# A hybrid conv and DeltaNet layer on eight cores: inverse blocks joined by 32x32 products, gate and score steps moved, sums folded

## Chip, cores, metric

One Trainium2 chip (trn2), one program on all 8 NeuronCores. Each core has the engines TensorE (PE), VectorE (DVE), ScalarE (ACT) and GpSimd (POOL), with SyncE (SP) issuing most transfers; each runs its own instructions in order and they meet through semaphores. The metric is the device time of the slowest core in microseconds (us); lower is better.

## What is computed

One layer, float32, for a prompt of 1024 rows and 8 running streams of 16 rows. Core c computes rows of the prompt up to its own 128, and stream c.

```python
xn   = rmsnorm(x, norm1_g)
b_a, c_a, x_a, qkv, z, beta_raw, a_raw, gate_a, gate_b = split(xn @ w_in)
y_a  = (b_a * causal_conv(c_a * x_a, conv_a_w)) @ w_a_out
q, k, v = split(silu(causal_conv(qkv, conv_qkv_w)))            # q, k scaled to norm 1 per head
g    = -exp(a_log) * softplus(a_raw + dt_bias); beta = sigmoid(beta_raw)
gc   = cumsum(g)                                               # within a chunk
A    = strict_lower(kk * exp(gc_i - gc_j) * beta)              # kk = k @ k.T
sol  = triangular_solve(I + A, [v * beta, k * beta * exp(gc)])
U    = w_v - w_k @ S;  o = (q * exp(gc)) @ S + (q @ k.T * decay) @ U;  S = S * g_last + k_t.T @ U
y_b  = (rmsnorm(o, onorm_g) * silu(z)) @ w_b_out
h    = x + (sigmoid(gate_a) * y_a + sigmoid(gate_b) * y_b) @ w_o
out  = rmsnorm(h + square(relu(rmsnorm(h, norm2_g) @ w_up)) @ w_down, final_g)
```

## The kernel before

The kernel works transposed, features in partitions, on 1040 columns (1024 rows and 16). Precise products split a number into an fp32r part and the rest: `hi*hi + hi*lo + lo*hi`.

**Order.** `plan()` (L172) writes one list of steps by hand; each engine's block walks it and executes what it has for a step, so the list is the order of every engine's queue, and a step that waits holds up all that stands behind it on its engine. Its stages:

- Front: x tiles arrive, ACT makes `x_hi`, DVE `x_lo` (L1315), PE the first three kv units and the gate projection, after a warm-up on zeros (L664).
- kv units (L643): 24 units, n = 3f + g, for the 8 tiles f of k and v and 3 column groups g. DVE evacuates each (L1373), the causal conv is three DVE passes (L1438) behind an ACT tap (`conva`, `conv`), then ACT's tanh and DVE's product (`convo`, L1445). Weights of tile f are split by ACT (`hi`, cast) and DVE (`rest`, `kv_lo`, L1308), and kv unit 3f waits for them. Unit n uses the bank of unit n - 4 and waits until that is evacuated.
- Between them: `gates1` (sums of squares, the row scale by POOL's power), `rows` (the scale broadcast), `turn` (gates turned to rows, L728, ACT's copies L1094), `gates` 0 to 4 (29 small DVE steps, each waiting for the one before, with three ACT functions after part 0 and after part 4's copies), `own` (xn of the core's columns).
- `tick` t (from n = `FIRST_TICK` = 14 on, one a unit): keys of chunk t turned, squared; for chunk t - 1 the decays (L762), scores (L766) and `minus_a` (L1467).
- `solve` 0 to 10: DVE transposes the 32x32 diagonal blocks out of `minus_a` (L1480, once for each 32 partitions) and inverts all of them by 60 small steps (L1489, L1491), then turns them twice (L1494, L1497). POOL's part of `solve` 0 holds a power over 36 columns (L1772). Units of the list `UNITS` (each one weight block of 512 KB, 16 PE records) are taken between the parts: two per part, the first units 0 to 3 being gates (tanh by ACT, L1216), unit 4 the first q, whose evacuation ACT and POOL share (L1229, L1838 to L1852). After unit 18 and unit 20 (`OP_AFTER`) stand the steps `op` 0 and 1, PE's decay and score products of the core's own rows (L878 to L893), with ACT and DVE parts. Unit n < 16 uses one of four banks, later ones one of two.
- Chain, one turn t for each chunk: `e1`, `e2` join pairs of 32x32 inverses to 64x64 (L781, L789), `e3`, `e4` join those to 128x128 (L801, L811), `e5` to `e8` carry the state.
- Then `wo`, 32 `up` and 8 x 4 `dn` units of the MLP, with weights split by ACT (L1203) and DVE or every third POOL (L1595, L1824). In `up`, POOL makes the rest of the hidden rows (L1856), and DVE may not write `hid` again before POOL has read it. At the first `dn` unit PE sums the squares of h over 8 tiles (L1001); after each `dn` tile it adds the squares of the result (L1009, L1010); then the final scale and two output DMAs.

`e1` before, full 128x128 products on masked operands (POOL makes `n1`, `dx`, `dxt` from a mask and a spread of the blocks, three passes of 128x512 for each chunk):

```python
for h in range(H):
    done = mm(ps[:, 2, h * P:(h + 1) * P], n1[:, c % 2, h, :], dxt[:, c % 2, h, :], start=True, stop=True)
```

In the trace each fp32 product is two PE records. A record's duration is its latency; how long PE was held is seen from one start to the next.

Of the kernel before, what the change touches and what calls it, by code (L numbers as in the profile page):

```python
# [25 lines left out]
ALU = mybir.AluOpType  # L26
# [33 lines left out]
C_ID, C_ONE, C_LOW, C_UP, C_BLK_LOW, C_BLK_UP, C_OFF = (n * P for n in range(7))  # L60
C_END = 7 * P
# [59 lines left out]
FIRST_TICK = 14  # L121
OWN_AT = 20
CONVO_AT = 0
REST_AT = 1

N_FOUR = 16
GATES_AT = (8, 9, 10, 11, 13)
# [3 lines left out]
SOLVE_END = 1  # L131
# [13 lines left out]
FIRST_BANKS = (0, 1, 2, 3, 7, 4)  # L145
SSQ_BANK, ROW_BANKS, ROW_REST = 5, (5, 6), (7, 384)
# [3 lines left out]
O_BANK, OT_BANK = (6, 3), (7, 5)  # L150

# [7 lines left out]
def constants():  # L159
    c = np.zeros((P, C_END), np.float32)  # L160
    i, j = np.arange(P)[:, None], np.arange(P)[None, :]
    c[:, C_ID:C_ID + P] = i == j
    c[:, C_ONE:C_ONE + P] = 1
    c[:, C_LOW:C_LOW + P] = j < i
    c[:, C_UP:C_UP + P] = i <= j
    c[:, C_BLK_LOW:C_BLK_LOW + P] = (i // QP == j // QP) & (j <= i)
    c[:, C_BLK_UP:C_BLK_UP + P] = (i // QP == j // QP) & (i <= j)
    c[:, C_OFF:C_OFF + P] = (i // QP % 2 == 1) & (j // QP == i // QP - 1)
    return c


def plan():  # L172
# [13 lines left out]
    for n in range(3 * KV):  # L186
# [3 lines left out]
        if n == 3:  # L190
            steps += [("hi", 2), ("rest", 2), ("gates1", 0)]
        if n == 4:
            steps.append(("rows", 0))
        if n == 5:
            steps += [("turn", 0), ("conva", 0), ("conv", 0), ("hi", 3), ("late", 0), ("rest", 3), ("convo", 0), ("conva", 1)]
        if g == 0 and 1 < f < KV - 1:
            if f > 2:
                steps.append(("hi", f + 1))
        if g == REST_AT and 2 < f < KV - 1:
            steps.append(("rest", f + 1))  # L200
        if g == 1 and f > 1:
            steps.append(("conva", f))
        if n == OWN_AT:
            steps.append(("own", 0))
        if n in GATES_AT:
            steps.append(("gates", GATES_AT.index(n)))
# [8 lines left out]
    assert tick == NCH + 1  # L215
# [38 lines left out]
def build():  # L254
# [57 lines left out]
    blk_low, blk_up, off = (con[:, n:n + P] for n in (C_BLK_LOW, C_BLK_UP, C_OFF))  # L312
# [45 lines left out]
    dec = at("decay", yb + 2 * T4, 2, H, P)  # L358
    ksq = at("k_squares", yb + 6 * T4, H, P)
# [20 lines left out]
    dx, dxt = at("d_inv", xe, 2, H, P), at("d_inv_t", xe + 2 * T4, 2, H, P)  # L380
    n1 = at("n_pairs", xe + 4 * T4, 2, H, P)
    in1 = at("inner1", xe + 6 * T4, 2, H, P)
# [38 lines left out]
    def late(name, *shape, dt=F32):  # L421
# [16 lines left out]
    rr2 = late("mlp_scale", OWN)  # L438
    f_s, f_t = late("f_sum", OWN), late("f_scaled", OWN)
    diag_f = late("diag_f", P)  # L440
    diag_fs = late("diag_fs", SLEN)
# [34 lines left out]
    n1_done, dxt_done, dx_done, e1_done, in1_done, e2_done, t1_done, e3_done, t11_done, e4_done, t_done = (sem(n) for n in (  # L476
        "n1_done", "dxt_done", "dx_done", "e1_done", "in1_done", "e2_done", "t1_done", "e3_done", "t11_done", "e4_done", "t_done"))
# [15 lines left out]
                         "fin_diag", "fin_bc", "y_out", "outs"))  # L493

# [49 lines left out]
    def diagonal(tensor, to, c, a, mask):  # L544


        spread = lambda m: m.rearrange("p (q c) -> p q c", c=QP)[:, None, :, :].to_broadcast([P, H, P // QP, QP])
        return tensor(to[:, c % 2, :, :].rearrange("p h (q c) -> p h q c", c=QP),
                      a[:, H * c:H * c + H, None, :].to_broadcast([P, H, P // QP, QP]), spread(mask), ALU.mult)

    with ps_es, nc.Block() as block:
        @block.sync
        def _(sp):
# [76 lines left out]
            for half in range(2):  # L630
                sp.wait_ge(y_done_f, half + 1)
                sp.dma_start(y_t[:, 4 * half:4 * half + 4, :], yy[:, 4 * half:4 * half + 4, :]).then_inc(outs, 16)
# [3 lines left out]
        def _(pe):  # L636
# [23 lines left out]
            def front_products():  # L660

                pe.wait_ge(set_up, N_SET)
# [51 lines left out]
            def rows_scale():  # L714

                pe.wait_ge(diag_done, 2)
                pe.wait_ge(ba_f_out, 3)
# [6 lines left out]
            def turn_gates():  # L724

                pe.wait_ge(rbc_done, 2)
                for c in range(NC):
                    done = nc.tensor.transpose(ps[0:rows(c), 5, 16 * c:16 * c + 16], ba_f[:, cols(c)], ident[0:4 * H, 0:4 * H])  # L728
                done.then_inc(ba_turned, 1)
# [40 lines left out]
            def e1(c):  # L770
                pe.wait_ge(n1_done, c + 1)
                pe.wait_ge(dxt_done, c + 1)
# [7 lines left out]
                for h in range(H):  # L780
                    done = mm(ps[:, 2, h * P:(h + 1) * P], n1[:, c % 2, h, :], dxt[:, c % 2, h, :], start=True, stop=True)  # L781
                done.then_inc(e1_done, 1)

            def e2(c):
                pe.wait_ge(dx_done, c + 1)
                pe.wait_ge(in1_done, c + 1)
                pe.wait_ge(*((t1_done, c) if c else released[N_FOUR - 1]))
                for h in range(H):
                    done = mm(ps[:, 3, h * P:(h + 1) * P], dx[:, c % 2, h, :], in1[:, c % 2, h, :], start=True, stop=True)  # L789
                done.then_inc(e2_done, 1)  # L790

            def e3(c):
                pe.wait_ge(t1_done, c + 1)
                if c >= 1:
# [189 lines left out]
            def split_unit(n, kind, i, part, bank):  # L984
# [12 lines left out]
                if kind == "dn" and i == 0 and part == 0:  # L997

                    pe.wait_ge(hsq_done, KD)
                    for k in range(KD):  # L1000
                        done = mm(ps[:, 4, 0:OWN], ones, hsq[:, k, :], start=(k == 0), stop=(k == KD - 1))  # L1001
                    done.then_inc(mlp_ssq, 1)
                if kind == "dn" and part == 3 and i:
                    final_sums(i - 1)

            def final_sums(d):

                pe.wait_ge(hfsq_done, d + 1)
                mm(ps[:, 5, 0:1], hfsq[:, d, 0:P], ones[:, 0:1], start=(d == 0), stop=(d == KD - 1))  # L1009
                done = mm(ps[0:SLEN, 7, 0:1], hfsq[:, d, P:OWN], ones[:, 0:1], start=(d == 0), stop=(d == KD - 1))  # L1010
                if d == KD - 1:
                    done.then_inc(fin_ssq, 1)

            def end():
                final_sums(KD - 1)
                pe.wait_ge(fin_diag, 2)
                mm(ps[:, 6, 0:P], ones, diag_f[:, :], start=True, stop=True)
                mm(ps[:, 6, P:OWN], ones[0:SLEN, :], diag_fs[0:SLEN, :], start=True, stop=True).then_inc(fin_bc, 1)
# [11 lines left out]
        def _(act):  # L1030
# [15 lines left out]
            def front():  # L1046
                nc.scalar.dma_start(kvw[:, 0, 0:KV_CUT], w_kv[0, :, 0:KV_CUT]).then_inc(kv_first, 16)
                nc.scalar.dma_start(vec[:, :], vectors).then_inc(con_in, 16)
# [43 lines left out]
            def turn_gates():  # L1092
                act.wait_ge(ba_turned, 1)
                nc.scalar.copy(bst[:, 0:CH, :], ps[:, 5, 0:16 * CH].rearrange("p (c b) -> p c b", c=CH)).then_inc(ba_out, 1)  # L1094
                nc.scalar.copy(bst[0:SLEN, CH, :], ps[0:SLEN, 5, 16 * CH:16 * NC]).then_inc(ba_out, 1)
# [30 lines left out]
            def tick(t):  # L1126
# [10 lines left out]
                if 0 <= t - 1 < NC:  # L1137
# [4 lines left out]
                    fn(dec[0:n, c % 2, :, 0:n], heads(7, n, n), ACT.Exp).then_inc(dec_done, 1)  # L1142

            def e1(c):
# [3 lines left out]
                nc.scalar.copy(in1[:, c % 2, :, :], heads(2, P, P)).then_inc(in1_done, 1)  # L1148
# [39 lines left out]
            def w_hi(n):  # L1188
# [735 lines left out]
```

## Time and profile before

| | |
|---|---|
| median of 3 runs | 478.67 us (478.33 to 479.65) |
| profiled execution | 478.52 us, span of its slowest core (core 2) 477.0 us |
| spans of the cores | 471.0 to 477.0 us |
| busy, share of the span | PE 444.3 us (93%), DVE 323.3 (68%), ACT 204.0 (43%), POOL 169.8 (36%) |
| HBM over the span | 151 GB/s |

The span runs from the first to the last instruction of a core; about 1.5 us lie around it. All rows are of core 2. "Busy" of PE counts overlapping latencies, so only the waits and the start times tell when it stood still.

### The profile page before, as it was taken

What the parts mean: (1) busy time and instruction counts of PE and PEld (TensorE: products, weight loads), DVE (VectorE), ACT (ScalarE), POOL (GpSimd) and SP (SyncE); (2) the same over time, 40 slices, a digit from 0 to 9 for tenths busy, and PEclk for the clock granted to TensorE, in tenths of its full rate; (3) what the DMA queues carried; (4) which work ended last, traced back from release to release, by engine and by line L of the source; (5) the groups of instructions that cost most, each with busy time, mean ns of one, the idle gap of its engine ahead of it and who ended that gap; (6) DMA issues with size and microseconds to landing.
All of it is one profiled execution on the core that took longest, in us unless ns stands there. A gap on an engine that the chain in (4) does not pass through costs nothing.

```text
span 477.0 us, 10212 instructions; the slowest of 8 cores (471.0 to 477.0 us)
## 1 busy us (share of the span) xinstructions
PE 444.3 (93%) x3375; PEld 426.6 (89%) x3375; DVE 323.3 (68%) x588; ACT 204.0 (43%) x442; POOL 169.8 (36%) x196
## 2 busy tenths in 40 slices
PE   5999995999999989999999999997999999999993
PEld 2898995999999988899999887996999889999992
DVE  1693588886796878865445447677777887577642
ACT  2860332255543233212132135055666665564640
POOL 1001020122130656388563001022777778434230
PEclk9699998899999999999999999999899999999996
DMA  7921011011123477563121166768567776678631
GB/s 167 319 96 47 0 45 44 1 45 46 47 88 125 166 250 240 173 196 116 45 89 46 45 232 211 205 202 270 185 235 227 234 262 255 231 241 269 230 105 49
DMA packets 22062, 72.51 MB, mean 152 GB/s; under 512 B 2936, under 2 KB 4348, under 8 KB 22012
## 3 DMA queue, kind: packets, MB, share of 16 engines
q1 hardware_dynamic: 21436, 71.24, 45.7%
q10 hardware_dynamic: 576, 0.63, 0.6%
q8 instruction: 28, 0.46, 0.4%
q14 instruction: 22, 0.18, 0.1%
HBM read 70.69 MB, written 1.17 MB: 151 GB/s over the span
## 4 chain that ended last, share of the span: by engine, by line
PE 61%; DVE 12%; DMA 7%; issue 7%; POOL 6%; ACT 4%; SPq 1%; DVEq 1%; ACTq 0%; POOLq 0%
PE ps L643 14%; PE ps L957 10%; PE ps L977 10%; DMA w_ring<-w_units 5%; PE ps L978 4%; DVE hidden_sq L1676 3%; DVE acc L1438 3%; POOL hidden L1856 3%; DMA x_raw<-x_t 2%; PE ps L867 2%; PE ps L951 2%; PE ps L650 2%; PE ps L855 2%; PE ps L840 2%; PE ps L766 2%
## 5 line engine op out<-in xcount | busy, mean ns | idle before, releaser
L1203 ACT CAST w_hi<-w_ring 128x1024 fp32r<-128x1024 f32 x67 | 69.8, 1047 | 19.1 <-DMA w_ring<-w_units 17.1
L1824 POOL TENSOR_TENSOR w_lo<-w_ring,w_hi 128x1024 fp32r<-128x1024 f32 x22 | 52.8, 2402 | 69.7 <-ACT w_hi L1203 64.3
L1595 DVE TENSOR_TENSOR w_lo<-w_ring,w_hi 128x1024 fp32r<-128x1024 f32 x45 | 60.9, 1357 | 20.2 <-ACT w_hi L1203 19.7
L643 PE MATMUL ps<-x_hi,kv_hi 128*128 128x348 f32 (+1 forms) x192 | 65.7, 342 | 8.6 <-DVE kv_lo L1308 5.1
L977 PE MATMUL ps<-h_scaled,w_hi 128*128 128x288 f32 x256 | 65.5, 344 | 4.7 <-DVE h_scaled L1604 2.9
L957 PE MATMUL ps<-xn,w_ring 128*128 128x144 f32 (+1 forms) x512 | 67.0, 288 | 2.9 <-ACT tanh_a L1216 1.8
L957 PEld LDWEIGHTS ps<-xn,w_ring 128*128 128x128 f32 x512 | 64.4, 190 | 3.8 <-issue 3.7
L977 PE MATMUL ps<-hidden,w_hi 128*128 128x288 f32 x256 | 64.3, 342 | 0.4 <-POOL hidden L1856 0.4
L643 PE MATMUL ps<-x_lo,kv_hi 128*128 128x348 f32 (+1 forms) x192 | 63.7, 332 | 0.0
L643 PE MATMUL ps<-x_hi,kv_lo 128*128 128x348 f32 (+1 forms) x192 | 63.6, 332 | 0.0
L978 PE MATMUL ps<-hidden,w_lo 128*128 128x144 f32 x256 | 57.8, 231 | 0.0
L978 PE MATMUL ps<-h_scaled,w_lo 128*128 128x144 f32 x256 | 56.1, 239 | 0.9 <-DVE h_scaled L1604 0.9
L977 PEld LDWEIGHTS ps<-h_scaled,w_hi 128*128 128x128 f32 x256 | 47.6, 194 | 5.8 <-issue 5.7
L978 PEld LDWEIGHTS ps<-h_scaled,w_lo 128*128 128x128 f32 x256 | 48.4, 196 | 1.1 <-issue 1.1
L977 PEld LDWEIGHTS ps<-hidden,w_hi 128*128 128x128 f32 x256 | 48.1, 188 | 0.7 <-issue 0.6
L978 PEld LDWEIGHTS ps<-hidden,w_lo 128*128 128x128 f32 x256 | 48.5, 191 | 0.0
L643 PEld LDWEIGHTS ps<-x_hi,kv_hi 128*128 128x128 f32 x192 | 38.0, 198 | 10.5 <-issue 10.4
L643 PEld LDWEIGHTS ps<-x_lo,kv_hi 128*128 128x128 f32 x192 | 38.1, 199 | 0.0
L643 PEld LDWEIGHTS ps<-x_hi,kv_lo 128*128 128x128 f32 x192 | 38.0, 198 | 0.0
L1438 DVE SCALAR_TENSOR_TENSOR acc<-pre,vec,acc 128x1043 f32<-128x1043 f32 x24 | 32.1, 1337 | 5.7 <-ACT acc L1118 3.6
L1856 POOL TENSOR_TENSOR hidden<-hidden_sq,hidden 128x144 fp32r<-128x144 f32 x32 | 29.3, 914 | 13.8 <-ACT hidden L1266 13.8
L1752 POOL COPY tails_q<-pre 128x6 f32<-128x6 f32 x8 | 3.3, 409 | 64.7 <-DVE pre L1375 64.7
(271 smaller groups left out, 830.3 us busy)
## 6 DMA issues: line engine op xcount, KB each, us to landing
w_ring<-w_units SPq DMA_DIRECT2D x107, 512.0 KB, 4.7
x_raw<-x_t SPq DMA_DIRECT2D x7, 520.0 KB, 13.2
kv_raw<-w_kv SPq DMA_DIRECT2D x7, 512.0 KB, 3.4
w_over_a<-w_units SPq DMA_DIRECT2D x4, 512.0 KB, 6.5
kv_raw<-w_units SPq DMA_DIRECT2D x2, 512.0 KB, 3.7
x_res<-x_t SPq DMA_DIRECT2D x1, 576.0 KB, 5.7
y_t<-y_sb SPq DMA_DIRECT2D x2, 288.0 KB, 2.1
w_over_hi<-w_units SPq DMA_DIRECT2D x1, 512.0 KB, 3.2
```

Source lines behind the costliest of these rows:

```text
L643: done = mm(ps[:, bank, 0:b - a], y[:, s, w], x[:, k, a:b], start=(k == 0 and n == 0), stop=(k == KD - 1 and n == 2))
L650: done = mm(ps[:, BA_BANK[g], 0:b - a], w8c[:, k, :], x[:, k, a:b], start=(k == 0 and n == 0), stop=(k == KD - 1 and n == 1))
L766: done = mm(ps[0:n, 5 + c % 2, h * P:h * P + n], kv[:, h, cols(c)], kv[:, h, cols(c)], start=True, stop=True)
L957: done = mm(ps[:, bank, 0:wide], w(k), xn[:, k, NOWN - wide:NOWN], start=(k == 0), stop=(k == KD - 1))
L977: whole = lambda: mm(ps[:, bank, 0:2 * OWN], hi[:, w], x, start=first, stop=last)
L978: rest = lambda: mm(ps[:, bank, 0:OWN], lo[:, w], x[:, 0, :], start=False, stop=False, skip_group_check=True)
L1203: nc.scalar.copy(sw_hi[m % NSPLIT][:, :], slot_of(n)).then_inc(hi_act, 1)
L1438: both(acc[:, :], pre[:, f % 2, w:w + wide], cw(H + f, w), acc[:, :], ALU.mult, ALU.add).then_inc(conv_done, 1)
L1595: tensor(sw_lo[m][:, :], slot_of(n), sw_hi[m][:, :].bitcast(F32), ALU.subtract).then_inc(lo_dve, 1)
L1676: both(hid[:, i % 3, :], up_s[:, m, :], 0.0, up_s[:, m, :], ALU.max, ALU.mult).then_inc(sq_hid, 1)
L1824: tensor(sw_lo[m][:, :], slot_of(n), sw_hi[m][:, :].bitcast(F32), ALU.subtract).then_inc(lo_pool, 1)
L1856: tensor(hidc[:, f, 1, :], hid[:, f % 3, :], hidc[:, f, 0, :].bitcast(F32), ALU.subtract).then_inc(hid_lo, 1)
```

## The change

- `plan()`: `turn` and gate parts 0 to 2 directly behind `gates1`; part 3 behind `rows`, part 4 at n = 6. The weight splits of tiles 4 and 5 come at n = 8 and n = 11. Ticks start at n = 15; ACT's tick stands ahead of its tap. The last tick comes after n = 23 and after unit 0, which is taken ahead of it; `SOLVE_END` is 0, so that e1 of chunk 0 follows as many units as before.
- Blocks: ACT copies the 4 diagonal blocks of each head's `minus_a` into `packed`, POOL masks them, and `solve` 0 is one transpose over 128 partitions.
- `e1`, `e2`: 8 products of 32x32 on row and column groups instead of 4 of 128x128; the masks, the passes of POOL and the adding of the diagonal go; ACT copies the diagonal blocks into `tt`, which POOL clears once.
- Sums: POOL folds h's squares 8 to 1 at up unit 8, and the result's squares tile by tile; PE sums once. In `dn`, the second half of the bank is added by DVE directly (h times the mean is added ahead of the scale), without ACT's copy.
- End: spare products, one broadcast product instead of two, output in parts of 5 and 3 tiles, the second issued by ACT. Front: the warm-up waits for two memsets only, vectors are loaded first.

```diff
-FIRST_TICK = 14
+FIRST_TICK = 15
+EARLY_REST = 4
-GATES_AT = (8, 9, 10, 11, 13)
+CUMULATED_AT = 6
-SOLVE_END = 1
+SOLVE_END = 0
...
         if n == 3:
-            steps += [("hi", 2), ("rest", 2), ("gates1", 0)]
+            steps += [("hi", 2), ("rest", 2), ("gates1", 0), ("turn", 0), ("gates", 0), ("gates", 1), ("gates", 2)]
         if n == 4:
-            steps.append(("rows", 0))
+            steps += [("rows", 0), ("gates", 3)]
...
+        if n == CUMULATED_AT:
+            steps.append(("gates", 4))
...
+        if g == 2 and 1 < f < EARLY_REST:
+            steps += [("hi", f + 2), ("rest", f + 2)]
...
     steps.append(("convo", KV - 1))
-    assert tick == NCH + 1
+    take(1)
+    steps += [("tick_act", tick), ("tick", tick)]
+    assert tick == NCH
     steps.append(("solve", 0))
...
             def e1(c):
-                pe.wait_ge(n1_done, c + 1)
-                pe.wait_ge(dxt_done, c + 1)
+                if c == 0:
+                    pe.wait_ge(solved, 2)
...
                 for h in range(H):
-                    done = mm(ps[:, 2, h * P:(h + 1) * P], n1[:, c % 2, h, :], dxt[:, c % 2, h, :], start=True, stop=True)
+                    for a, b in PAIRS:
+                        done = mm(ps[b:b + QP, 2, h * QP:(h + 1) * QP], an[a:a + QP, c, h, b:b + QP],
+                                  inv_t[a:a + QP, H * c + h, :], start=True, stop=True)
...
+                    pe.wait_ge(h_folded, 3)
+                    mm(ps[:, 4, 0:OWN], ones, hsq[:, 0, :], start=True, stop=True).then_inc(mlp_ssq, 1)
...
+                if 0 <= t - 2 < CH:
+                    c = t - 2
+                    act.wait_ge(an_done, c + 1)
+                    for q in range(P // QP):
+                        p = slice(q * QP, (q + 1) * QP)
+                        done = nc.scalar.copy(packed[p, H * c:H * c + H, :], an[p, c, :, p])
+                    done.then_inc(blocks_done, 1)
...
+            def set_diagonals(c, e):
+
+                for q in range(P // QP):
+                    p = slice(q * QP, (q + 1) * QP)
+                    done = nc.scalar.copy(tt[p, c % 4:c % 4 + e - c, :, p],
+                                          inv_t[p, H * c:H * e, :].rearrange("p (c h) j -> p c h j", h=H))
+                done.then_inc(diag_blocks, 1)
...
-                    slots = an[:, :, :, :].rearrange("p c h j -> p (c h) j")
-                    for q in range(P // QP):
-                        p = slice(q * QP, (q + 1) * QP)
-                        done = nc.vector.transpose(inv_rows[p, :, :].rearrange("p i c -> p c i"),
-                                                   slots[p, 0:CH * H, p].rearrange("p s c -> p c s"))
-                    solve_step(done)
+                    dve.wait_ge(masked, CH)
+                    solve_step(nc.vector.transpose(inv_rows[:, :, :].rearrange("p i c -> p c i"),
+                                                   packed[:, :, :].rearrange("p s c -> p c s")))
...
                     pool.wait_ge(kv_done, 3 * KV)
-                    pairs(0)
+                    pool.wait_ge(xn_done, 1)
+                    nc.gpsimd.memset(tt[:, :, :, :], 0.0).then_inc(tt_zero, 1)
...
                 elif kind == "up":
+                    if i == FOLD_AT:
+                        for n, half in enumerate((4, 2, 1)):
+                            pool.wait_ge(*((h_folded, n) if n else (hsq_done, KD)))
+                            tensor(hsq[:, 0:half, :], hsq[:, 0:half, :], hsq[:, half:2 * half, :], ALU.add).then_inc(h_folded, 1)
```

## Rows read from the trace of the kernel before

**Rows 1.** The waits: engine, line, releaser: total, times, longest us

```profile
PE ps L643 <- DVE kv_lo L1308: 5.1, 1, 5.1
PE ps L957 <- ACT tanh_a L1216: 1.8, 1, 1.8
```

**Rows 2.** The chain of waits, kv units: start us, us, what

```profile
80.83 10.15 PE ps L643 x48
...
96.34 3.82 PE ps L643 x24
...
144.57 3.78 PE ps L643 x24
```

**Rows 3.** Windows: busy PE, PEld, DVE, ACT, POOL, then PEclk, DMA share, GB/s

```profile
80.00:90.00 10.00, 9.17 (x43) 9.20 (x44) 8.16 (x20) 2.00 (x3) 1.35 (x3) 0.71 0.15 52
160.00:170.00 10.00, 8.24 (x67) 8.06 (x66) 8.72 (x15) 2.19 (x9) 7.50 (x11) 1.00 0.69 211
```

**Rows 4.** Timeline of DVE, 45 to 81 us: start us, us, instruction

```profile
49.47 1.35 DVE L1373 TENSOR_TENSOR pre<-ps,row_scale 128x348 f32<-128x348 f32 x3 [3.88 <-ACT row_scale L1090]
...
69.86 0.22 DVE L1394 TENSOR_TENSOR gate_raw<-gate_halves 128x72 f32<-128x72 f32 x1
...
79.36 1.22 DVE L1308 TENSOR_TENSOR kv_lo<-kv_raw,kv_hi 128x1024 fp32r<-128x1024 f32 x1
```

**Rows 5.** Timeline of POOL, the front and the start of the solve

```profile
1.62 0.95 POOL L1727 MEMSET w8c<- 128x1024 f32 x1
...
157.16 6.12 POOL L1772 TENSOR_TENSOR rk<-kss,minus_half 128x36 f32<-128x36 f32 x1
...
165.08 0.20 POOL L1838 COPY q_pre<-vec 128x3 f32<-128x3 f32 x1
```

**Rows 6.** The chain of waits, 169 to 202 us

```profile
169.32 6.19 PE ps L957 x48
...
197.51 1.26 PE ps L893 x16
...
200.98 1.07 PE ps L781 x8
```

**Rows 7.** Timeline of DVE, 150 to 200 us

```profile
150.06 4.13 DVE L1438 SCALAR_TENSOR_TENSOR acc<-pre,vec,acc 128x1043 f32<-128x1043 f32 x3
...
157.04 7.98 DVE L1480 STREAM_TRANSPOSE inv_rows<-minus_a 32x1024 f32<-32x1024 f32 x4 [0.17 <-DVE kv L1446]
...
193.16 0.24 DVE L1489 TENSOR_TENSOR inv_part<-inv_rows 128x84 f32<-128x84 f32 x1
...
196.36 2.06 DVE L1494 STREAM_TRANSPOSE inv<-inv_rows 128x1024 f32<-128x1024 f32 x1
198.53 1.25 DVE L1497 STREAM_TRANSPOSE inv_t<-inv 128x1024 f32<-128x1024 f32 x1
```

**Rows 8.** The chain of waits: e1 of chunk 1, e4 of chunk 0, the h sum

```profile
206.93 0.89 PE ps L781 x8
...
216.74 0.61 PE ps L811 x8
...
401.13 2.00 PE ps L1001 x16
```

**Rows 9.** Timeline of PE, the small tick products of 16 rows

```profile
148.28 0.36 PE L762 MATMUL ps<-con,g_steps 16*16 16x16 f32 x8
148.57 0.36 PE L766 MATMUL ps<-kv 128*16 128x16 f32 x8
```

**Rows 10.** Timeline of POOL, two of its weight rests in the up units

```profile
361.81 2.39 POOL L1824 TENSOR_TENSOR w_lo<-w_ring,w_hi 128x1024 fp32r<-128x1024 f32 x1 [0.24 <-ACT w_hi L1203]
...
368.24 2.40 POOL L1824 TENSOR_TENSOR w_lo<-w_ring,w_hi 128x1024 fp32r<-128x1024 f32 x1 [0.24 <-ACT w_hi L1203]
```

**Rows 11.** Timelines of ACT and PE at the end

```profile
466.78 0.28 ACT L1257 COPY lo_part<-ps 128x144 f32<-128x144 f32 x1 [2.82 <-PE ps L977]
...
471.53 0.76 PE L1017 MATMUL ps<-diag_f,con 128*128 128x128 f32 x2 [1.83 <-DVE diag_fs L1701]
```

More of the change, by code:

```diff
@@ L58 @@
 COL_GB = COL_GA + D
-C_ID, C_ONE, C_LOW, C_UP, C_BLK_LOW, C_BLK_UP, C_OFF = (n * P for n in range(7))
-C_END = 7 * P
+C_ID, C_ONE, C_LOW, C_UP, C_UNDER = (n * P for n in range(5))
+C_END = 4 * P + QP
 V_G1, V_G2, V_FG = 0, KD, 2 * KD
@@ L190, in plan @@
         if n == 3:
-            steps += [("hi", 2), ("rest", 2), ("gates1", 0)]
+            steps += [("hi", 2), ("rest", 2), ("gates1", 0), ("turn", 0), ("gates", 0), ("gates", 1), ("gates", 2)]
         if n == 4:
-            steps.append(("rows", 0))
+            steps += [("rows", 0), ("gates", 3)]
         if n == 5:
[L195 to L199, printed above, removed]
+            steps += [("conva", 0), ("conv", 0), ("hi", 3), ("late", 0), ("rest", 3), ("convo", 0), ("conva", 1)]
+        if g == 0 and EARLY_REST < f < KV - 1:
+            steps.append(("hi", f + 1))
+        if g == REST_AT and EARLY_REST < f < KV - 1:
             steps.append(("rest", f + 1))
+        if n >= FIRST_TICK:
+            steps.append(("tick_act", tick))
         if g == 1 and f > 1:
@@ L311, in build @@
     low, up = con[:, C_LOW:C_LOW + P], con[:, C_UP:C_UP + P]
-    blk_low, blk_up, off = (con[:, n:n + P] for n in (C_BLK_LOW, C_BLK_UP, C_OFF))
+    under = con[:, C_UNDER:C_UNDER + QP]
     small_at = [r_small]
@@ L358, in build @@
     dec = at("decay", yb + 2 * T4, 2, H, P)
+    packed = at("a_blocks", yb + 4 * T4, CH * H, QP)
     ksq = at("k_squares", yb + 6 * T4, H, P)
@@ L788, in e2 @@
                 for h in range(H):
-                    done = mm(ps[:, 3, h * P:(h + 1) * P], dx[:, c % 2, h, :], in1[:, c % 2, h, :], start=True, stop=True)
+                    for a, b in PAIRS:
+                        done = mm(ps[b:b + QP, 3, h * QP:(h + 1) * QP], inv[b:b + QP, H * c + h, :],
+                                  in1[b:b + QP, c % 2, h, :], start=True, stop=True)
                 done.then_inc(e2_done, 1)
@@ L997, in split_unit, with last_sums, spare @@
                 if kind == "dn" and i == 0 and part == 0:
[L999 to L1012, printed above, removed]
+                    pe.wait_ge(h_folded, 3)
+                    mm(ps[:, 4, 0:OWN], ones, hsq[:, 0, :], start=True, stop=True).then_inc(mlp_ssq, 1)
+                if kind == "dn" and part == 3 and i == KD - 1:
+                    pe.wait_ge(hf_folded, KD - 2)
+                    mm(ps[:, 5, 0:1], hfsum[:, 0:P], ones[:, 0:1], start=True, stop=False)
+                    mm(ps[0:SLEN, 7, 0:1], hfsum[:, P:OWN], ones[:, 0:1], start=True, stop=False)
+            def last_sums():
+                d = KD - 1
+                pe.wait_ge(hfsq_done, KD)
+                mm(ps[:, 5, 0:1], hfsq[:, d, 0:P], ones[:, 0:1], start=False, stop=True)
+                mm(ps[0:SLEN, 7, 0:1], hfsq[:, d, P:OWN], ones[:, 0:1], start=False, stop=True).then_inc(fin_ssq, 1)
             def end():
-                final_sums(KD - 1)
+                spare(N_SPARE[0])
+                last_sums()
+                spare(N_SPARE[1])
                 pe.wait_ge(fin_diag, 2)
-                mm(ps[:, 6, 0:P], ones, diag_f[:, :], start=True, stop=True)
-                mm(ps[:, 6, P:OWN], ones[0:SLEN, :], diag_fs[0:SLEN, :], start=True, stop=True).then_inc(fin_bc, 1)
+                mm(ps[:, 6, 0:OWN], ones, diag_f[:, :], start=True, stop=True).then_inc(fin_bc, 1)
+            def spare(count):
+                for n in range(count):
+                    mm(ps[:, 4, 0:2 * OWN], sw_hi[(NU - 1 - N_MIX) % NSPLIT][:, 0:P], hidc[:, n, :, :], start=True, stop=True)
             todo = {"kv": kv_unit, "gates1": lambda n: gates1(), "rows": lambda n: rows_scale(), "turn": lambda n: turn_gates(),
```

150 lines of the change are left out of this document (86 added, 64 removed).

## The prediction

> **What bounds the kernel now.** I read the waits of TensorE (PE) first: it is busy 93% of the span, so only its work and its few stalls can pay. Two stalls count here, 5.1 us for one kv_lo of VectorE (DVE) and 1.8 us for tanh_a of ScalarE (ACT) [rows 1]. Then the chain of waits: after the long stall 48 products of L643 take 10.15 us, where 24 take 3.82 later, 7.6 for 48; so the stall also costs 2.5 us of clock, and from there to 148 us PE works without a break, one kv unit with its tick every (144.57 - 96.34) / 8 = 6.03 us [rows 2]. The windows show the cause: the granted clock is 0.71 in 80 to 90 us, that is partly 1.2 GHz instead of 2.4, after PE had stood still; in 160 to 170 us, where PE waited 1.8 us, it stays at 1.00 [rows 3]. So I ask of each edit what PE work it takes away, and which order of DVE, ACT or GpSimd (POOL) PE will meet next.
>
> **Part 1, gate and score steps moved.** The late kv_lo (f=4) ended at 79.36 + 1.22 = 80.6, as DVE's order put the gate steps and conv 2 ahead of it [rows 4]. In the new order gate parts 0 to 2 (17 small steps, 0.3 us from start to start as from 69.86 on, plus 0.7 for ACT's three functions between) start at 49.47 - 3.88 = 45.6, where DVE idled, and end at 51.5. The evacuations of kv 0 to 2 (1.5 us) start there instead of at 49.47, 2 us late; part 3 (7 steps, 2.1) follows. The turned gates were copied by ACT just ahead of its first tap; now that is done long before, DVE's wait for the tap shrinks, and conv 0 starts only 0.7 later. Part 4 with its exponentials before convo 1 (5 steps, ACT's three functions, then ACT's tanh behind them) costs 2.2 more: kv 8, evacuated just ahead of 69.86, is now at 72.8. But kv_hi and kv_lo 4 stand directly behind it, some 2.7 us for ACT's tap, its cast and DVE's 1.22: 75.5. PE is 0.6 ahead (its nine turns fill a wait at 45) and has 1.0 of gates3 more, so it asks for them at 76.1: the stall is gone, with some 0.6 us to spare. Unit 12 starts at 76.1 instead of 80.83, at full clock (2.5 less), and gates3 and tick 0 have left the stretch: unit 15 starts at 87.6 instead of 96.34. The ticks come one unit later, so unit 15 has the short one; seven periods of 6.03 bring unit 23 to 134.1, its end to 137.9, tick 8 to 140.1. DVE's later kv_lo (f=5 at 85.9, f=6 at 102, f=7 at 117) come ahead of PE by the same walk. Unit 0 thus starts at 140.1 instead of 149.6: **9.4 us ahead**.
>
> **Part 2, what takes it back.** DVE now evacuates kv 23, waits for tick 8's scores (PE ends them at 140.1, ACT's exponential and DVE's four steps take 2.0) and only then runs conv 7: 142.1. Before, 7.0 us passed from its start at 150.06 [rows 7] to POOL's first big step at 157.16 [rows 5]; with the last small scores now between (0.6) that is 149.8. It has the power over 36 columns, 6.12 us; about 0.7 of small steps; and a new memset of 2048 columns, by the memset of 1024 in 0.95 [rows 5] some 1.9 us, in place of the pairs. The q history copy, 165.08 before [rows 5], comes at 158.4. PE's unit 9 needs a bank whose tanh stands behind that q unit in ACT's order; PE resumed 4.2 us after the copy, at 169.32 [rows 6], so now at 162.6. Its nine units 0 to 8 of 2.0 us and tick 9 are done by 159: it stalls 3.5 us instead of 1.8, and is 6.7 ahead.
>
> **Part 3, the packed blocks.** Four transposes of 32 partitions take 7.98 us; one over 128 partitions and the same columns 2.06 [rows 7]. The eight sets of four packing copies on ACT and masks on POOL lie beside PE work; the last set ends about 149.6. DVE's inversion starts at 151.7 instead of 165.0. That alone would take 13 us from it, but the taking of one unit ahead of tick 9 moves the scores op 1 from behind solve 10 to before it. Solve 10 now waits for PE's op 1, which ended at 197.51 + 1.26 = 198.8 [rows 6]; less 6.7 that is 192.1. Then DVE: 0.6 for op 1, six steps (193.16 to 196.2, one of 1.26 among them: 2.0 without), transposes of 2.06 and 1.25 [rows 7], with their latencies 6.3: e1 of chunk 0 at 198.4, against 200.98 before [rows 6]. PE has only one unit (2.2 us) to run meanwhile and **stalls 4.1 us**. So of 9.4 only 2.6 are left.
>
> **Part 4, the 32x32 products.** 16 blocks of e1 and e2, each 8 records in 0.89 us [rows 8], become 16 records of 32x32. Nearest rows: 16x16, 8 records from 148.28 to 148.57, 36 ns each [rows 9]; 64x64, 8 records in 0.61, 76 ns [rows 8]. 32 lies a third of the way: 49 ns, 0.79 us a block, **1.6 us less** in all; the ends give 5.0 less and 5.3 more. The evacuations (two of 32 partitions for one of 128), the diagonal copies and POOL's lost masks run beside PE; without that cover the first diagonal copies, about 2 us on ACT, would hold the next c unit's bank.
> The Trainium skill (TensorEngine Tiling (Array Packing), Key Properties) says that a change of tiling mode drains TensorE. In the 64x64 rows, with 128-wide work on either side, a drain is already in the 76 ns. By the page every block of the change enters and leaves another mode, which puts the sum at the dear end.
>
> **Part 5, sums.** The hsq sum of 16 records, 2.00 us [rows 8], becomes one of 2: 1.7 less. The 24 records of hf sums that go, at 1.26 / 16 = 79 ns [rows 6]: 1.9 less. In exchange POOL folds 576 + 288 + 144 columns in the up stage: at 2.39 us for 1024 [rows 10] 2.4, with latencies 2.8. These units run at 6.43 us for three (its w_lo at 361.81 and 368.24 [rows 10]), in a loop of DVE, ACT and POOL in which POOL idles some 1.1; so hid_lo comes 1.7 late, and as PE waits for this loop and not the other way, **1.7 more**. Bounds 0 and 2.8. The new h_den and hf folds lie beside dn's PE work.
>
> **Part 6, end and front.** ACT's copy of the rest, 0.28 with its latency 0.5 [rows 11], leaves the last chain. The scale's broadcast ran at 1.2 GHz as two products, 471.53 to 472.8; as one, kept warm by spare products, 0.5: 0.8 less. The spares (12, then 8, of 0.155) end near where PE is wanted, +0.1. Output parts 5 and 3: 0.1 less. Together **1.3 less**. In front, the warm-up starts 0.5 earlier and vectors are loaded first; but k=1 waits for its x tile anyway: nothing, with 1 us either way.
>
> **Sum.** -2.6 - 1.6 - 1.7 - 1.9 + 1.7 - 1.3 = -7.4 us. The two new stalls of 3.5 and 4.1 lie between the 1.8 that left the clock whole and the 5.1 that was followed by a fall [rows 1, 3]. Of two such stalls I charge one fall, 2.5 us by rows 2: **-4.9**; none and two are the ends. The profiled execution took 478.52 us (span 477.0, 1.5 around it), 0.15 under the median of 478.67: 473.6 there, 473.8 by the median.
>
> **Rivals.**
> (A) The second stall is milder, or neither cools the clock: 2.5 to 6.6 us better, 467.2 to 471.3. For it: my 4.1 us rests on DVE's order of op 1 and solve 10. Against: both are plain in the step list, and the waits are in order on DVE.
> (B) The small products run at the 16x16 pace or overlap: 3.4 better, 470.4. The page TensorE: Matmul & The Clock Gate of the Trainium skill (Part 3) says that tiles in different row and column groups run side by side. The two blocks of a pair lie in such groups; no row here shows it, and nothing in a row is below 36 ns.
> (C) Slower: each small record costs 76 ns or more, for loads and drains. At 76 the blocks take 5.3 more instead of 1.6 less: -4.9 + 6.9 = +2.0, 480.7. The sign turns where 256 records have lost 4.9 us, 19 ns each: from 68 ns a record on.
> (D) The change does not do what it says: kv_lo 4 is still late. My walk has 0.6 us to spare; if DVE comes 3 us later, PE loses about 2.4 and the clock's 2.5 again, and all behind it comes 4.9 later than forecast: 473.8 + 4.9 = 478.7, no change.
>
> **Numbers.** Forecast 0.45, A 0.2, B 0.12, C 0.12, D 0.11. The range, 467 to 480, takes in the forecast with none or two falls, A, B, D, and C up to 73 ns. No change is within 0.3%, 1.4 us, what a measurement of this kernel can tell. Faster: forecast, A, B nearly whole, 0.76; same: D's most, 0.1; slower: C and the rest, 0.14.
>
> **What would show it.** PE without a wait for kv_lo near 76, clock at 1.0 from 60 to 150; unit 0 near 140; a stall of 3 to 4 us before unit 9 for tanh; one inv_rows transpose of 2 us near 150; DVE idle before solve 10 and PE waiting 4 us for inv_t near 196; e1 and e2 in 0.8 us; the L1001 sum in 0.25; the chain at the end 1.3 shorter. Wrong would be: no stall at e1, records of 32x32 beyond 68 ns, or a kv_lo that PE still waits for.

## The result and the profile after

The changed kernel took 497.24 us (median of 10 runs, 493.72 to 499.59) against 478.58 for the kernel before in the same timing: ratio 1.0403, interval 1.0379 to 1.0428. That is **slower by 4%**, where 473.8 was forecast.

The first view to read is that of the cores (span, mean granted clock of TensorE):

```profile
core 0: 490.8 us, clock 0.911
...
core 7: 495.3 us, clock 0.912
die 0 (median of its cores): 492.3 us, clock 0.914
die 1 (median of its cores): 492.5 us, clock 0.913
```

In the kernel before the clock was 0.966 to 0.986 on all cores. The windows of core 7 tell where it went (columns as in [rows 3]):

```profile
60.00:140.00 80.00, 80.00 (x559) 79.59 (x558) 63.76 (x124) 45.04 (x146) 13.53 (x25) 1.00 0.16 58
140.00:160.00 20.00, 17.00 (x148) 16.57 (x146) 15.21 (x36) 5.74 (x20) 11.04 (x12) 1.00 0.64 170
162.00:165.00 3.00, 3.00 (x15) 3.00 (x14) 2.37 (x7) 1.69 (x6) 1.56 (x5) 0.50 0.04 15
175.00:195.00 20.00, 19.77 (x142) 18.78 (x141) 3.30 (x7) 5.00 (x17) 6.24 (x18) 0.81 0.63 201
200.00:300.00 100.00, 95.07 (x884) 84.80 (x884) 41.64 (x131) 28.68 (x76) 11.44 (x20) 0.80 0.32 103
340.00:400.00 60.00, 54.74 (x423) 53.40 (x423) 47.44 (x72) 37.34 (x77) 42.20 (x32) 0.97 0.71 224
```

The reader is to see three levels. 1.00 is 2.4 GHz and 0.50 is 1.2 GHz, as before; 0.81 stands in no stretch of that profile of the kernel before. The clock's records have it from 170 to 174 us on every core until 332 or 333 us, broken by short falls to 0.50.

This level takes cores in pairs (0 and 1, 2 and 3, 4 and 5, 6 and 7). Of 44 pairs in the 11 executions of that timing 29 had a mean clock of 0.90 to 0.92 and spans of 487 to 498 us, the other 15 a clock of 0.965 to 0.986 and spans of 469 to 476 us, and every execution had a pair of the first kind. The time is that of the slowest core, so one pair sets it: the stretch costs some 20 us where the whole change was to bring 5. Now and then any kernel here has a pair or a die at such a clock, and the ratios of the experiments leave those executions out.

Behind the clock stand the waits and the chain. Of TensorE's waits from 140 to 215 us (columns as in [rows 1]):

```profile
PE ps L967 <- ACT tanh_a L1262: 4.6, 1, 4.6
PE ps L788 <- DVE inv_t L1541: 2.7, 1, 2.7
```

The wait for kv_lo [rows 1] is gone; that for tanh_a has grown from 1.8 to 4.6, and one for inv_t is new.

### The profile page after: what moved, and what is told of

Read it like the earlier page. It is cut to its first block, busy times and chain, and to the rows that moved or that the text cites. A ratio compares the mean times of both kernels' runs of the same rounds, so it can differ in the third digit from the quotient of the medians.

```text
span 495.3 us, 10477 instructions; the slowest of 8 cores (487.6 to 495.3 us)
## 1 busy us (share of the span) xinstructions
PE 464.3 (94%) x3483; PEld 440.5 (89%) x3483; DVE 310.6 (63%) x593; ACT 218.2 (44%) x494; POOL 153.9 (31%) x192
## 4 chain that ended last, share of the span: by engine, by line
PE 57%; DMA 12%; DVE 10%; ACT 7%; POOL 7%; issue 6%; ACTq 1%; DVEq 0%; POOLq 0%; SPq 0%
PE ps L649 18%; PE ps L967 13%; DMA w_ring<-w_units 9%; PE ps L961 4%; DVE hidden_sq L1723 3%; DVE w_lo L1642 2%; PE ps L987 2%; POOL w_lo L1867 2%; DMA kv_raw<-w_kv 2%; ACT w_hi L1244 2%; POOL hidden L1913 2%; PE ps L877 2%; PE ps L850 2%; PE ps L772 1%; PE ps L768 1%
## 5 line engine op out<-in xcount | busy, mean ns | idle before, releaser
L967 PE MATMUL ps<-xn,w_ring 128*128 128x144 f32 (+1 forms) x512 | 81.4, 327 | 4.6 <-ACT tanh_a L1262 4.6
L967 PEld LDWEIGHTS ps<-xn,w_ring 128*128 128x128 f32 x512 | 77.8, 223 | 5.5 <-issue 5.1
L1642 DVE TENSOR_TENSOR w_lo<-w_ring,w_hi 128x1024 fp32r<-128x1024 f32 x45 | 59.5, 1325 | 23.1 <-ACT w_hi L1244 22.9
L987 PE MATMUL ps<-h_scaled,w_hi 128*128 128x288 f32 x256 | 67.3, 349 | 6.8 <-DVE up_sum L1719 5.7
L649 PE MATMUL ps<-x_hi,kv_hi 128*128 128x348 f32 (+1 forms) x192 | 64.2, 335 | 2.4 <-DVE x_lo L1362 2.4
L649 PE MATMUL ps<-x_lo,kv_hi 128*128 128x348 f32 (+1 forms) x192 | 62.6, 326 | 0.0
L649 PE MATMUL ps<-x_hi,kv_lo 128*128 128x348 f32 (+1 forms) x192 | 62.6, 326 | 0.0
L987 PEld LDWEIGHTS ps<-h_scaled,w_hi 128*128 128x128 f32 x256 | 48.7, 197 | 8.6 <-issue 8.6
L1485 DVE SCALAR_TENSOR_TENSOR acc<-pre,vec,acc 128x1043 f32<-128x1043 f32 x24 | 33.3, 1387 | 3.5 <-ACT acc L1135 1.6
L1872 POOL TENSOR_TENSOR o_f<-o_v,minus_half 128x4 f32<-128x4 f32 (+1 forms) x2 | 2.0, 1007 | 93.0 <-DVE o_v L1624 93.0
```

The lines of the kernel that those rows point to most:

```text
L649: done = mm(ps[:, bank, 0:b - a], y[:, s, w], x[:, k, a:b], start=(k == 0 and n == 0), stop=(k == KD - 1 and n == 2))
L967: done = mm(ps[:, bank, 0:wide], w(k), xn[:, k, NOWN - wide:NOWN], start=(k == 0), stop=(k == KD - 1))
L987: whole = lambda: mm(ps[:, bank, 0:2 * OWN], hi[:, w], x, start=first, stop=last)
L1485: both(acc[:, :], pre[:, f % 2, w:w + wide], cw(H + f, w), acc[:, :], ALU.mult, ALU.add).then_inc(conv_done, 1)
L1642: tensor(sw_lo[m][:, :], slot_of(n), sw_hi[m][:, :].bitcast(F32), ALU.subtract).then_inc(lo_dve, 1)
```

## Experiments

Eighteen runs, of fourteen kernels, follow in six groups; each group ran on one chip, beside the kernel before. The first three groups ran on two chips, the others on three more.

### The three parts alone

Plan only (the gate and score steps, rests and one unit ahead of tick 9 as in the change; GpSimd's `pairs(1)` waits for the first block product, which costs this kernel some 2 us there):

```diff
-FIRST_TICK = 14
+FIRST_TICK = 15
-SOLVE_END = 1
+SOLVE_END = 0
...
```

> The kernel before with the plan of the change alone: the gate and score steps at their new places, one solve entry taken at a time, the earlier rests and due times; the packed blocks, the 32x32 products and the sums stay as before. Theory P, that the plan brings the clock level of 0.81 (the profile of the changed kernel stands at it from about 170 to 332 us on all cores, with falls near 162 and 196 us before it): this run shows 0.81 over 100 us or more and takes 490 to 500 us. Theory D, that the new 32x32 products and packed copies bring it: the level stays 1.0 outside short falls and the time is 472 to 480 us.

Measured: 482.24 us, 1.0027 [1.0008, 1.0046].

Packed blocks and 32x32 products only:

```diff
                 for h in range(H):
-                    done = mm(ps[:, 2, h * P:(h + 1) * P], n1[:, c % 2, h, :], dxt[:, c % 2, h, :], start=True, stop=True)
+                    for a, b in PAIRS:
+                        done = mm(ps[b:b + QP, 2, h * QP:(h + 1) * QP], an[a:a + QP, c, h, b:b + QP],
+                                  inv_t[a:a + QP, H * c + h, :], start=True, stop=True)
...
```

> The kernel before with the packed blocks and the 32x32 products alone, its plan and its sums as before. Theory P: no stretch at 0.81, and 476 to 479 us (1.6 us fewer of block products, and the wait for the score unit's K/V stays). Theory D: a stretch at 0.81 of 100 us or more, 490 to 500 us.

Measured: 485.13 us, 1.0049 [1.0015, 1.0084]. TensorE reaches op 0 at 191.7 us, new_sums on the same chip at 189.6; from e1(0) to the last e2 it takes 60.3 us, new_sums 61.6. The part brings a stall of its own, 3 us near 165, and gives 1.3 back.

Sums, folds and output parts only:

```diff
-                    pe.wait_ge(hsq_done, KD)
-                    for k in range(KD):
-                        done = mm(ps[:, 4, 0:OWN], ones, hsq[:, k, :], start=(k == 0), stop=(k == KD - 1))
-                    done.then_inc(mlp_ssq, 1)
+                    pe.wait_ge(h_folded, 3)
+                    mm(ps[:, 4, 0:OWN], ones, hsq[:, 0, :], start=True, stop=True).then_inc(mlp_ssq, 1)
...
```

> The kernel before with the changed sums, folds and output parts alone. Both theories: no stretch at 0.81. By the sum of the prediction 3 to 5 us less, 474 to 476 us; a cause in the weight ring's transfers of the changed kernel (waits of 1 to 2 us near 390 to 410 us there) would leave 477 to 480 us.

Measured: 481.26 us, 1.0002 [0.9982, 1.0022].

Everything but the plan (`SOLVE_END` 1, `FIRST_TICK` 14, gates where they were):

> The changed kernel with the plan of the kernel before: packed blocks, 32x32 products and sums are in, the gate and score steps, rests and due times are where they were. Theory P: no stretch at 0.81, 472 to 476 us. Theory D: 0.81 over 100 us or more, 488 to 498 us.

Measured: 479.47 us, 0.9967 [0.9944, 0.999].

No part brought the long stretch: a core at 0.93 or less came in 2 of 10 executions of the blocks, 1 of 10 of the sums, none of the other two, and 2 of 31 of the kernel before. All four, though, showed 0.81 in short stretches near 150 to 195 and 310 us, some 15 us long at most. So neither theory stood here, and the chip came under suspicion.

### The change again, and two parts together

> The changed kernel itself, unaltered, timed beside the kernel before on the chip of this call. In the first timing of the changed kernel the cores went by pairs (0 and 1, 2 and 3, and so on): pairs at a mean clock of 0.90 to 0.92 took 488 to 498 us, pairs at 0.965 to 0.985 took 469 to 476 us, and in every run at least one pair was of the first kind. Theory W, that the whole change brings the long stretch at 0.81 on any chip: again 494 to 500 us, with pairs of the first kind in nearly every run. Theory C, that it was the chip of that call: 474 to 480 us here, no pair at 0.92 or below, and 0.81 in stretches of some 15 us only, as the four partial kernels showed them.

Measured: 480.33 us, 0.9997 [0.9952, 1.0043]; no core under 0.95.

> The plan of the change together with the packed blocks and 32x32 products; the sums, folds and output parts stay as before. Theory W with the plan and the blocks as the pair of parts that brings the long stretch: 490 to 500 us. Theory C: 476 to 481 us.

Measured: 479.5 us, 0.9969 [0.9942, 0.9997].

> The plan of the change together with the sums, folds and output parts; the blocks are joined by the 128x128 products of before. Theory W with the plan and the sums as the pair of parts that brings the long stretch: 490 to 500 us; otherwise, and by theory C, 476 to 481 us.

Measured: 482.98 us, 1.0047 [1.0027, 1.0067].

The 4% are not the change's on every chip. But on this one it gains nothing either. Where the gain goes shows in the start of TensorE's stages, the mean over the eight cores, taken from the traces (us):

```
kernel                unit 0  op 0   e1(0)  last e2  last e8  hsq sum  end    span
before                147.0   187.8  198.3  259.6    290.2    397.7    468.6  474.1
before_again          146.4   188.4  199.6  261.1    291.6    399.4    469.7  475.1
changed, after_again  138.6   185.9  200.8  261.7    292.6    402.3    471.6  476.4
changed, after_third  138.6   183.5  198.2  258.9    289.8    398.6    468.5  473.4
late_rk               138.5   180.8  195.7  256.7    287.7    397.7    466.0  470.8
late_rk_fill          139.0   181.2  196.3  255.6    286.3    393.3    462.4  467.2
three_edits           138.1   178.0  192.8  251.8    282.5    388.3    457.4  462.2
```

Unit 0 starts 8 us early, and at e1(0) not one of them is left. The chain of waits of after_again shows what eats them (start us, us, what):

```profile
149.53 6.13 POOL rk L1828
156.09 0.25 issue
156.34 1.80 POOL t_t L1834
158.15 0.14 POOL q_pre L1881
158.42 1.35 ACT q_taps L1275 x4
159.91 1.10 POOL q_taps L1890 x2
161.14 0.46 POOL q_taps L1890
161.91 0.46 ACT tanh_a L1262 x2
162.44 25.48 PE ps L967 x160
```

GpSimd has the power of rk and the new clearing of t_t ahead of the query convolution for which ScalarE, and behind it TensorE, wait. Then comes the end of the solve, in after_third:

```profile
190.52 1.28 PE ps L903 x16
191.90 0.22 DVE o_qe L1606 x2
...
194.50 2.04 DVE inv L1538
196.64 1.26 DVE inv_t L1541
197.90 0.35 issue
198.25 0.64 PE ps L788 x16
```

Solve step 10 stands behind op 1 on VectorE, and TensorE has one unit for these 6.4 us.

### Taking the two stalls out

`late_rk` moves GpSimd's eight microseconds behind the queries; `late_rk_fill` also gives TensorE a unit ahead of e1(0):

```diff
-SOLVE_END = 0
+SOLVE_END = 1
...
             def solving(part):
                 if part == 0:
                     nc.gpsimd.memset(ivs_n[:, :, :], 0.0).then_inc(set_up, 1)
+                if part == 7:
                     pool.wait_ge(rk_done, 3 * NC)
...
                     nc.gpsimd.memset(tt[:, :, :, :], 0.0).then_inc(tt_zero, 1)
```

> The changed kernel with GpSimd's power of rk (6.1 us), its two products and the clearing of t_t (1.8 us) moved from solve step 0 to solve step 7, behind the convolutions of the queries. Theory S, that these 8 us in GpSimd's queue make the stall of TensorE near 157 to 162 us and with it give back most of the lead: no stall there, no fall of the clock at 159 to 166 us, the first own score products at 181 us instead of 185.9, the first block product at 196 instead of 200.8, 475 to 477 us. Rival V, that VectorE's solve steps set the first block product anyhow: the score products come at 181 us, the block product stays at 200 to 201, 479 to 481 us.

Measured: 476.45 us, 0.9913 [0.988, 0.9945]; op 0 at 180.8, e1(0) at 195.7. Theory S stands: of TensorE's waits from 140 to 215 us the longest is now that for inv_t, tanh_a is not among them, and no core falls to 0.50 from 150 to 185 us.

```profile
PE ps L788 <- DVE inv_t L1541: 4.2, 1, 4.2
PE ps L967 <- DMA w_ring<-w_units: 0.8, 2, 0.5
```

> The same, and one unit of products back between the last solve step and the first block product, as the kernel before has it (SOLVE_END 1). Theory S with the wait of 4 us ahead of the first block product being TensorE's own idle time: 2 to 4 us less than the kernel without that unit, 472 to 475 us. If the wait is covered otherwise: no difference.

Measured: 473.1 us, 0.9838 [0.979, 0.9887].

> Both edits on the plan and blocks of the change with the sums, folds and output parts of the kernel before. By the traces so far the sums give 2.8 us of products and 1.1 us at the end and lose 2.4 us to the fold on GpSimd and 1.5 us to waits for the weight ring, so the two kernels should be within 1 us of each other: 472 to 475 us. If the sums of the change are worth their 3 us of the prediction, this one is 3 us slower than the other, 475 to 478 us.

Measured: 474.04 us, 0.9858 [0.9807, 0.9909]. The sums of the change are worth 1 us or nothing.

> The kernel before, unaltered, for a profile on the chip of the others: the starts of its stages, its stretches at the clock level 0.81 and its falls, to set beside those of the partial kernels. Both theories expect stretches at 0.81 of 15 us or less near 155, 180 and 310 us, as all kernels showed there, the first block product at 200 to 201 us, and 479 to 481 us.

Measured: 482.18 us; its stages stand in the table, its short stretches at 0.81 where the other kernels of that chip have them.

### The stretch at 0.81 on other chips, and the fold

> The changed kernel, unaltered, in one more call. If the long stretch at 0.81 belongs to the chip of the first timing: 478 to 482 us here on another chip, and about 497 us if it is that chip again. If it comes and goes on any chip: some runs at 490 us and above among others at 480.

Measured: four of six executions at 495 to 497 us with a pair at 0.90 to 0.92, two at 476.6 with none (the kernel before had 478.62). The trace in the table is one of the two; it has no record at 0.81.

> The changed kernel with GpSimd's power and clearing at solve step 7 and one unit ahead of the first block product, once more: 471 to 475 us. If the long stretch is there for the changed kernel in this call: 471 to 475 us should it need the stall of TensorE near 160 us and its fall to 0.5, 488 to 494 us if it doesn't.

Measured: 469.78 us, 0.9803 [0.9768, 0.9838]; no such pair in four executions.

The fold undone, with the eight products of the kernel before in its place:

```diff
-                    if i == FOLD_AT:
-                        for n, half in enumerate((4, 2, 1)):
-                            pool.wait_ge(*((h_folded, n) if n else (hsq_done, KD)))
-                            tensor(hsq[:, 0:half, :], hsq[:, 0:half, :], hsq[:, half:2 * half, :], ALU.add).then_inc(h_folded, 1)
```

> The same kernel with the MLP's squares summed by eight products on TensorE as before, and no fold of them on GpSimd. By the traces the fold makes the products of the up stage end some 2.4 us later and saves 1.75 us of TensorE: 0.5 to 1 us less than with the fold. By the prediction's term, 1.7 us less of products and 1.7 us more wait: no difference; if the fold is hidden behind the units, 1.7 us more.

Measured: 467.57 us, 0.9771 [0.9729, 0.9814], 2.2 us less than with the fold, more than either theory gave. The up stage (here from the last product of `od`, a step of the o part ahead of wo, to the start of the hsq sum) takes 97.4 us instead of 99.9. What follows, up to the last product of dn, takes 64.6 without the fold and 64.5 with it, although without it there are 1.75 us more of products.

> The changed kernel with the plan of the kernel before, once more: 477 to 481 us, 0.996 to 1.0 of before. If the long stretch is there for the changed kernel in this call and needs its plan: still 477 to 481 us; if it needs the blocks or the sums: 488 to 496 us.

Measured: 479.82 to 520.29 us, five of six executions with pairs at 0.92 or less, though its plan is that of before; the kernel before had such pairs in one of seven. So the plan is not needed, which leaves the blocks or the sums; neither was timed alone on a chip that shows the long stretch. In one and the same execution, windows of core 0 and of core 3:

```profile
215.00:300.00 85.00, 78.81 (x810) 70.15 (x809) 44.18 (x128) 29.07 (x71) 2.36 (x3) 1.00 0.37 115
```

```profile
215.00:300.00 85.00, 82.18 (x752) 73.45 (x750) 35.59 (x113) 23.44 (x62) 3.46 (x4) 0.80 0.28 94
```

Core 0 issues 810 products in these 85 us, core 3 only 752, with less idle time: a slower clock, no new wait. The two kernels that had the stretch in most executions of this group have TensorE stalled for 3 to 5 us near 157 to 168 us on every core. In the two that never had it the longest such stall is 3.0 us, on one core. Hence the next pair.

The stall kept, the unit added (`SOLVE_END` 1 alone on the changed kernel):

> The changed kernel with one unit put back ahead of the first block product (SOLVE_END 1), GpSimd's power and clearing left at solve step 0: the stall near 157 to 162 us stays, the one near 195 to 200 us goes. For the time at full clock: 3 to 4 us less than the changed kernel, 473 to 477 us. If the stall near 160 us and the restart behind it bring the long stretch at 0.81: on a chip that shows it at all, pairs of cores at 0.90 to 0.92 and runs at 488 to 494 us. If it takes both stalls, or the one near 195 us, none. A chip with stretches of 15 us at 0.81 near 150 to 190 us in every kernel shows the long one for neither.

Measured: 477.72 us, 0.9934 [0.9899, 0.9968]; 6 of 13 executions with a core at 0.93 or less, four of them at 482 to 483 us, the others at 494 and 508. The seven without took 474.5 to 477.7 us.

The stall taken out (the `part == 7` edit on old_plan):

> The changed kernel with the plan of before and GpSimd's power and clearing at solve step 7: no stall near 164 to 168 us. For the time at full clock 3 to 5 us less than with the stall, 474 to 477 us. If the stall brings the long stretch: no pair of cores at 0.92 or below. If it is the 32x32 products or the packed copies: pairs at 0.90 to 0.92 as often as before, five runs in six, on a chip that shows it at all.

Measured: 474.0 us, 0.9889 [0.983, 0.9947]; no stall near 164 to 168 us in its trace, yet 2 of 6 executions with such pairs, and 5 of 17 of the kernel before in this group, whose stall there is 2.0 us. **The theory that the stretch needs the stall falls**: two kernels without a stall of that size show the stretch. The traces are of executions without the stretch.

All three edits on the changed kernel (that of no_fold) once more:

> The changed kernel with GpSimd's power and clearing at solve step 7, one unit ahead of the first block product, and the MLP's squares summed on TensorE: 0.973 to 0.985 of the kernel before at full clock, 466 to 472 us. If this kernel escapes the long stretch at 0.81: no pair of cores at 0.93 or below in any run. If the stretch comes with the chip and falls on any kernel: such pairs about as often as in the kernel before of the same call.

Measured: 466.39 us, 0.974 [0.9708, 0.9772]; no such pair in six executions, one in eleven of the kernel before. This version beats both kernels: 12 us less than the kernel before.

## Why the prediction was wrong

**What failed first is not in the prediction at all.** Its clock has two levels [rows 3], and its falls cost 2.5 us each. The changed kernel met a third, 0.81, for 160 us. The Trainium skill states it (TensorE: Matmul & The Clock Gate, Part 1: a peak-current limiter that takes a whole die to 13/16 of TensorE's clock once three cores of it run dense products). The profile of the kernel before had TensorE busy 93% of the span without it, and so it was no rival. It should have been, on the slower side. The records agree with 13/16 (0.8125), but not with the whole die: in the first timing it fell on pairs (29 of 44). A pair at it took some 20 us more. The step of the prediction that failed is the clock's term in its sum: one fall, 2.5 us, with no lower level beside it, not even at the edge of the range.

On the first chip it came with the change: all 11 executions had it, of the kernel before 1 of 10 (told by its 497.32 us). On a later chip it came in 4 of 6 (1 of 7), on another in none of 6 (0 of 21), and on one more a variant and the kernel before had it about alike (6 of 13, 5 of 17). So whether the change makes it likelier on any chip is not settled, and what starts it was not found: it needs neither the new plan nor the stall. On the plan of the change, the kernels with the late power and the unit ahead of e1(0) had it in none of 23 executions, on three chips where the kernel before had it in 3 of 48. That is too few to tell them from the kernel before, and on the old plan the same two edits did not keep it away (2 of 6).

**Part 1 held.** Against the kernel before, where both stay at 1.0 (after_third), unit 0 starts 8.4 us early (9.4 forecast), kv_lo is never late, and the clock is 1.00 from 60 to 150. Rival D falls.

**Parts 2 and 3 named the right stalls**, and the account up to e1(0) comes out: 2.6 us left less 2.5 for one fall is 0.1, and 0.1 was measured (198.3 to 198.2). To a tenth that is luck: the lead at unit 0 was 1.0 us smaller than forecast, yet at op 0 it was 4.3, where 6.7 less the fall is 4.2. TensorE stood 3.9 to 4.9 us near 157 to 162 (3.5 forecast) and 3.5 to 4.5 near 192 to 199 (4.1), on cores 0, 4 and 7 of after_third, from start to start of products. But there are **two falls**: behind the first stall on six of the eight cores, behind the second on all, as late as 206 us. The second lies on the first chunk, which takes 7.0 us where it took 5.8: 1.2 us that were not charged. Rival A (neither cools) is the opposite of what happened.

**Part 4 had the wrong row and the wrong limit.** A block of 16 records takes 0.37 us in the chain, 23 ns each, less than the 36 of [rows 9] and far from the 49 taken, so rival C falls and B's pace is beaten. But the unit behind a block has become slower. The chain of the kernel before, then that of after_third (start us, us, what):

```profile
206.93 0.89 PE ps L781 x8
207.82 2.02 PE ps L957 x16
209.84 0.89 PE ps L789 x8
210.73 1.96 PE ps L957 x16
```

```profile
205.65 0.37 PE ps L788 x16
206.02 2.21 PE ps L967 x16
208.23 0.37 PE ps L797 x16
208.60 2.16 PE ps L967 x16
```

A block saves 0.52 us and its unit gives 0.2 back, which is where the drain of Part 4 would show. What is left is 0.33 a block, by estimate 5.2 us for 16, three times the 1.6 forecast. The chain of e1 starts, though, tells another story: from chunk to chunk 5.83, 5.76, 8.15, 8.78, 8.97, 8.94, 8.94 us before, and 5.83, 5.11, 7.25, 8.18, 9.05, 9.0, 9.0 in fill_second. The first gains nothing, as TensorE waits some 0.6 us there for VectorE (ya_in, on core 1); in new_blocks it takes 5.11. From the second to the fourth each gains 0.6 to 0.9, the last three nothing. ScalarE's timeline at chunk 6 (after_third) says why:

```profile
244.91 0.52 ACT L1173 COPY inner<-ps 32x128 f32<-32x128 f32 x2 [4.13 <-PE ps L788]
245.46 1.22 ACT L1187 COPY t_t<-inv_t 32x128 f32<-32x128 f32 x4
246.70 0.59 ACT L1207 COPY u_rows<-ps 128x512 f32<-128x512 f32 x1
```

The four diagonal copies stand ahead of u_rows, and TensorE waits for it:

```profile
PE ps L877 <- ACT u_rows L1207: 3.5, 4, 0.9
```

From chunk 4 on, where they begin one by one, they are not beside TensorE's work, as the step had it, and nothing was charged. Net it is 2.0 us over seven chunks (55.4 to 53.4), near the 1.6 forecast only because two errors cancel: the pace was priced too dear and the copies at nothing.

**Parts 5 and 6.** The end is 1.1 us shorter (last product to last of end: 6.03 before, 4.88 after), 1.3 forecast. The fold costs 2.5 us in the up stage (fill_second against no_fold), inside its bounds of 0 and 2.8 but above the 1.7 taken. GpSimd's line, between two rests of weights, and the durations of its three additions (shortest, median and longest, ns):

```profile
349.30 4.03 POOL L1910 TENSOR_TENSOR h_squares<-h_squares 128x576 f32<-128x576 f32 x3
```

```profile
L1910 POOL TENSOR_TENSOR h_squares<-h_squares x3: 502/1415/1825, 349.3 to 352.8; 128x576 f32<-128x576 f32 x1, 128x288 f32<-128x288 f32 x1, 128x144 f32<-128x144 f32 x1
```

From the first start to the last end they take 4.0 us, where the pace of [rows 10] gave 2.4, and 2.8 with latencies. The 576 columns take 1.4 us, near that pace, but the 288 take 1.8; why was not found.

Behind it, the 3.6 us of products that leave the stretch from the hsq sum on shorten it by 1.3 (65.4 to 64.1, means of four kernels each). TensorE, which there waited 0 to 0.6 us for a weight's rest, waits 1.3 to 4.0 now on the eight cores of after_third. The slowest core:

```profile
PE ps L987 <- POOL w_lo L1867: 2.6, 2, 1.9
PE ps L987 <- DVE w_lo L1642: 0.6, 1, 0.6
```

So the parts came to nothing together (new_sums: 1.0002), where 3.2 us were forecast. Whether the weights' transfers or GpSimd's new folds of hf hold the rests back was not told apart.

**The sum at full clock**: 0.1 to e1(0), 0.3 in the chain (1.6 forecast; the second fall took the rest), 0.4 behind it (3.2 forecast): 0.7 us of mean span, 474.1 to 473.4, where 4.9 were forecast. The step that failed there is Part 5: with Part 6 it was to give 3.2 us and gave 0.4, as the fold was priced too low and the waits for the weights' rests were put at nothing. In time that was 476.6 on one chip and 480.3 on another, the kernel before at 478.6 and 480.6: half a per cent or none.

## What to carry to other kernels

When a stage is brought forward, walk the queue of every engine that it feeds up to the next stage: here eight microseconds of GpSimd work, which had cost TensorE 1.8 us while their stage was late, took back 5 of the 8 us of lead. Moving them behind the query steps gave 0.8%, and one unit more ahead of e1(0) another 0.7%, where the change itself had given nothing. Where products get cheap, the copies that feed them set the pace: price those. And time a kernel whose cores all run dense products on more than one chip, with the clock of each core beside the time, before a few per cent are put down to an edit.

## What the runs showed of the hardware

- TensorE's clock has a third level, 0.81, that can take cores by pairs. In the two traces that have it long (after, old_plan_second) it holds for some 160 us, from 170 to 178 us on, broken by short falls to 0.50: 752 products in 85 us against 810. On two chips every kernel showed it for some 15 us or less near 155, 180 and 310 us, and hardly ever long; on the others not short, but in some executions long.
- Records of 32x32 on alternating row and column groups follow each other every 23 ns (16 in 0.37 us), faster than 16x16 ones in one group (36 ns). The 128-wide unit behind such a block takes 0.2 us longer than behind a 128-wide one (2.21 and 2.02 us).
- GpSimd's power over 36 columns takes 6.1 us, as long as some 2600 columns of w_lo at the 2.39 us for 1024 of [rows 10]. Of its additions of h's squares the one of 576 columns takes 1.4 us and the one of 288 takes 1.8.
